# Moving a gate row from the weights of a matmul to its output

**Trace summary.** How to read it: one execution, slowest core, us unless ns; L and a number is a source line. 1 busy time by engine, 2 the same in 40 slices (tenths; PEclk the granted TensorE clock), 3 DMA queues, 4 the chain that set the end, 5 groups by cost and what they waited for, 6 DMA issues and landing times.

```text
span 1789.6 us, 25681 instructions
## 1 busy us (share of the span) xinstructions
PE 1671.6 (93%) x8017; PEld 1374.0 (77%) x8018; DVE 991.1 (55%) x1241; ACT 639.1 (36%) x923; POOL 325.3 (18%) x473
## 2 busy tenths in 40 slices
PE   6899999999996699999379999999999999999997
PEld 2588888988985477787357878888887888888885
DVE  1445445666659765663675673745676754453222
ACT  2511163222313766663404451523453623231110
POOL 0000010121114011011001331322232322122121
PEclk9999999999997798999559999999999999999999
DMA  9654434345546244232436585475759674431210
GB/s 317 221 188 172 173 108 110 92 102 124 102 99 172 89 153 139 88 104 94 165 137 210 197 312 176 177 272 189 265 188 340 219 282 147 164 94 66 69 56 27
DMA packets 141239, 286.39 MB, mean 160 GB/s; under 512 B 13905, under 2 KB 73345, under 8 KB 141185
## 3 DMA queue, kind: packets, MB, share of 16 engines
q1 hardware_dynamic: 111024, 187.07, 32.4%
q0 software_dynamic: 30160, 98.59, 16.1%
HBM read 235.27 MB, written 58.20 MB: 164 GB/s over the span
## 4 chain that ended last, share of the span: by engine, by line
PE 42%; DVE 4%; DMA 3%; issue 2%; DVEq 0%; POOL 0%; ACT 0%; POOLq 0%
PE bank L1338 13%; PE bank L1340 13%; PE bank L1339 13%; PE bank L1333 2%; DMA acc<-out_dram,aidx 1%; PE bank L1398 1%; DVE wi_l L1198 1%; PE bank L1362 1%; DMA out_dram<-acc,sidx 1%; DMA xg<-h_scratch,idx 0%; DVE xT_l L1484 0%; DVE acc L1507 0%; DVE wo_l L1202 0%; DVEq L1186 0%; DMA rb<-in_router_bias_dram 0%
## 5 line engine op out<-in xcount | busy, mean ns | idle before, releaser
L1338 PE MATMUL bank<-wi_h,xT_h 128*128 128x512 f32 x752 | 299.4, 398 | 8.0 <-issue 6.3
L1340 PE MATMUL bank<-wi_h,xT_l 128*128 128x512 f32 x752 | 295.4, 393 | 0.0
L1339 PE MATMUL bank<-wi_l,xT_h 128*128 128x512 f32 x752 | 294.9, 392 | 0.0
L492 PE MATMUL bank<-hT_h,w_h 128*128 128x512 f32 x512 | 203.9, 398 | 0.0
L494 PE MATMUL bank<-hT_h,w_l 128*128 128x512 f32 x512 | 199.7, 390 | 0.0
L493 PE MATMUL bank<-hT_l,w_h 128*128 128x512 f32 x512 | 199.6, 390 | 0.0
L1338 PEld LDWEIGHTS bank<-wi_h,xT_h 128*128 128x128 f32 x752 | 142.6, 190 | 37.5 <-issue 9.2
L1497 DVE SCALAR_TENSOR_TENSOR hid<-gate,w_slot,bank 128x512 f32<-128x512 f32 x47 | 35.1, 746 | 241.6 <-ACT gate L1426 241.6
L1340 PEld LDWEIGHTS bank<-wi_h,xT_l 128*128 128x128 f32 x752 | 142.4, 189 | 30.6
L1339 PEld LDWEIGHTS bank<-wi_l,xT_h 128*128 128x128 f32 x752 | 142.5, 190 | 28.6
L1198 DVE TENSOR_TENSOR wi_l<-wi,wi_h 128x1024 fp32r<-128x1024 f32 x128 | 150.5, 1222 | 12.5 <-ACT wi_h L1216 5.6
(11 more groups left out here) (237 smaller groups left out, 3009.0 us busy)
## 6 DMA issues: line engine op xcount, KB each, us to landing
wi<-in_moe_w_in_dram SPq DMA_DIRECT2D x128, 512.0 KB, 6.1
wo<-in_moe_w_out_dram SPq DMA_DIRECT2D x64, 512.0 KB, 5.6
w1r<-in_conv_w_pw_dram SPq DMA_DIRECT2D x32, 512.0 KB, 4.5
uv<-in_w_ada_dram SPq DMA_DIRECT2D x6, 2048.0 KB, 8.4
ada<-in_w_ada_dram SPq DMA_DIRECT2D x6, 2048.0 KB, 9.0
u_scratch<-misc POOLq DMA_DIRECT2D x32, 256.0 KB, 2.6
uv<-u_scratch SPq DMA_DIRECT2D x64, 128.0 KB, 4.6
out_dram<-uv POOLq DMA_DIRECT2D x16, 512.0 KB, 5.2
```

The costliest lines, as they stand in the source:

```text
L492: pe.matmul(ps, a_h, b_h, start=first, stop=False)
L1338: pe.matmul(ps, a_h, b_h, start=first, stop=False)
L1339: pe.matmul(ps, a_h, b_l, start=False, stop=False)
L1340: return pe.matmul(ps, a_l, b_h, start=False, stop=last)
```

**Old kernel.**

- time, median of 3 runs: 1786.88 us (1786.47 to 1789.91)
- profiled execution, its own time: 1791.32 us
- its span: 1789.6 us
- TensorE (PE) busy: 1671.6 us, 93%
- VectorE (DVE) busy: 991.1 us, 55%
- ScalarE (ACT) busy: 639.1 us, 36%
- GpSimd (POOL) busy: 325.3 us, 18%
- granted clock of TensorE, mean: 0.953

**Task.**

```python
def conv_mixer(h, w_pw1, b_pw1, w_dw, b_dw, ln_g, ln_b, w_pw2, b_pw2):
    a, g = jnp.split(h @ w_pw1 + b_pw1, 2, axis=-1)
    u = a * jax.nn.sigmoid(g)
    u = depthwise_causal_conv(u, w_dw, width=31) + b_dw
    u = layer_norm(u, ln_g, ln_b)
    return jax.nn.silu(u) @ w_pw2 + b_pw2

mods = silu(c) @ w_ada + b_ada                 # one row of 6 x 1024
sh1, sc1, g1, sh2, sc2, g2 = jnp.split(mods, 6)
h = rms_norm(x, norm_mix_g) * (1 + sc1) + sh1
x = x + g1 * conv_mixer(h, ...)
h = rms_norm(x, norm_ffn_g) * (1 + sc2) + sh2
x = x + g2 * grouped_moe(h, ...)               # 16 experts, the best 2 of the best group
```

**Change tried.** GpSimd no longer multiplies the pieces of the second pointwise matrix, and ScalarE rounds them as they come from DRAM. The bias row is no longer multiplied by g1 either. The residual becomes two operations: the product in PSUM times the row g1 into SBUF, which gives the bank back, and then the addition of x in SBUF. The load of the third block of x waits for one step less, since the bias row takes one step less.

```diff
--- before.py
+++ after.py
@@ -78,7 +78,7 @@
             def cb(name, shape, dt=F32, ctx=conv):
                 return sb(name, shape, dt, ctx)
 
-            gb_row = cb("gb_row", [P, D], F32R)
+            b2_hl = cb("b2_hl", [P, D], F32R)
             g1_row = cb("g1_row", [P, D])
             G2_row = cb("G2_row", [P, D])
             sh2_row = cb("sh2_row", [P, D])
@@ -197,7 +197,7 @@
                 vred_done, vacc_done, phase_done = fs("vred_done"), fs("vacc_done"), fs("phase_done")
                 v_in = [fs(f"v_in{r}") for r in range(2)]
                 w2_in = [fs(f"w2_in{i}") for i in range(3)]
-                w2_scaled, w2h_done, w2l_done = fs("w2_scaled"), fs("w2h_done"), fs("w2l_done")
+                y_scaled, w2h_done, w2l_done = fs("y_scaled"), fs("w2h_done"), fs("w2l_done")
                 mean_full, center_done, sq_done, qs_done, var_full = fs("mean_full"), fs("center_done"), fs("sq_done"), fs("qs_done"), fs("var_full")
                 std_done, rstd_done, scale_done, silu_done = fs("std_done"), fs("rstd_done"), fs("scale_done"), fs("silu_done")
                 sh_done, sl_done = fs("sh_done"), fs("sl_done")
@@ -340,7 +340,7 @@
                         elif C < 6:
                             load_ada(sp, C + 6)
                         elif C == 6:
-                            sp.wait_ge(gain_done, 4)
+                            sp.wait_ge(gain_done, 3)
                             load_x(sp, 2)
                         else:
                             sp.wait_ge(mods_row, NPIECE)
@@ -452,11 +452,7 @@
                             store_v(pool, cc - 2)
                         store_u(pool, 2 * (KD + cc))
                         store_u(pool, 2 * (KD + cc) + 1)
-                    for k in range(KD):
-                        if k == 1:
-                            store_v(pool, KD - 2)
-                        pool.wait_ge(w2_in[k % 3], 16 * (k // 3 + 1))
-                        pool.tensor_tensor(w2r[:, k % 3, :], w2r[:, k % 3, :], g1_row[:], ALU.mult).then_inc(w2_scaled, 1)
+                    store_v(pool, KD - 2)
                     for n in range(NT):
                         store_x1(pool, n)
                         store_h2(pool, n)
@@ -547,14 +543,14 @@
                     if h == 0:
                         pe.wait_ge(sl_done, n + 1)
                     if yn >= 2:
-                        pe.wait_ge(x1_half, yn - 1)
+                        pe.wait_ge(y_scaled, yn - 1)
                     cols_h = slice(h * H, (h + 1) * H)
                     for k in range(KD):
                         if yn == 0:
                             pe.wait_ge(w2l_done, k + 1)
                         product(pe, ps_y[h][:], s_h[:, n % TT, k, :], s_l[:, n % TT, k, :], w2_h[:, k, cols_h], w2_l[:, k, cols_h],
                                 k == 0, False)
-                    pe.matmul(ps_y[h][:], ones_hl[:], gb_row[0:LO + 1, cols_h], start=False, stop=True).then_inc(y_full, 1)
+                    pe.matmul(ps_y[h][:], ones_hl[:], b2_hl[0:LO + 1, cols_h], start=False, stop=True).then_inc(y_full, 1)
 
                 def turn_h2(pe, n):
                     pe.wait_ge(h2_done, n + 1)
@@ -679,7 +675,7 @@
                 def w2_hi(act, k):
                     if k == 0:
                         act.wait_ge(a_full, 2 * NC1)
-                    act.wait_ge(w2_scaled, k + 1)
+                    act.wait_ge(w2_in[k % 3], 16 * (k // 3 + 1))
                     act.copy(w2_h[:, k, :], w2r[:, k % 3, :]).then_inc(w2h_done, 1)
 
                 def square_v(act, n):
@@ -938,7 +934,9 @@
                             for r in range(2):
                                 dve.wait_ge(v_out[r], 16 * FP * (4 - r))
                                 dve.wait_ge(v_last[r], 16 * TT)
-                    dve.tensor_tensor(ybuf[:, i, cols_h], ps_y[h][:], xr[n % 2][:, cols_h], ALU.add).then_inc(x1_half, 1)
+                    dve.tensor_tensor(ybuf[:, i, cols_h], ps_y[h][:], g1_row[:, cols_h], ALU.mult).then_inc(y_scaled, 1)
+                    dve.wait_ge(y_scaled, 2 * n + h + 1)
+                    dve.tensor_tensor(ybuf[:, i, cols_h], ybuf[:, i, cols_h], xr[n % 2][:, cols_h], ALU.add).then_inc(x1_half, 1)
 
                 def second_norm(dve, n):
                     i = n % TT
@@ -1009,11 +1007,9 @@
                             dve.wait_ge(mods_row, 8)
                             dve.scalar_tensor_tensor(out=G2_row[:], in0=G2_row[:], scalar=1.0, in1=ng2_row, op0=ALU.add,
                                                      op1=ALU.mult).then_inc(gain_done, 1)
-                            dve.tensor_tensor(b2_row, b2_row, g1_row[:], ALU.mult).then_inc(gain_done, 1)
+                            dve.tensor_copy(b2_hl[:], b2_row).then_inc(gain_done, 1)
                             dve.wait_ge(gain_done, 2)
-                            dve.tensor_copy(gb_row[:], b2_row).then_inc(gain_done, 1)
-                            dve.wait_ge(gain_done, 3)
-                            dve.tensor_tensor(gb_row[LO:LO + 1, :], b2_row[LO:LO + 1, :], gb_row[LO:LO + 1, :].bitcast(F32),
+                            dve.tensor_tensor(b2_hl[LO:LO + 1, :], b2_row[LO:LO + 1, :], b2_hl[LO:LO + 1, :].bitcast(F32),
                                               ALU.subtract).then_inc(gain_done, 1)
                     for cc in range(KD):
                         C, cz = KD + cc, cc - 1
```

**After the run.** The kernel now needs 0.89% less time.

The changed kernel takes 1768.26 us (median of 3, 1768.22 to 1768.86), against 1786.88 us: a ratio of 0.9911, 95% interval 0.9883 to 0.9939. The prediction said 1776.5 us with a range from 1771 to 1783.5; the kernel gained 18.6 us where 10.4 were forecast.

The account below looks back on a forecast made before the run. TensorE was taken to bound both touched stages, with VectorE the pacer in the last depthwise groups. Terms -9.5 - 2.3 + 0.8 + 0.65 gave about -10.5 us, hence 1776.5 us, range 1771 to 1783.5.

Parts of the forecast that it names:

- the depthwise part ends 9.5 us earlier: Last eight depthwise groups: four or five VectorE operations, each stretched 2.2 us beside GpSimd multiplies, shorten; part ends about 9.5 us earlier.
- the last multiply is 2.3 us more: Before ScalarE's rounding of the last second-pointwise row: removing GpSimd's 2.34 us multiply from the wait saves 2.3 us more.
- 21 us of new VectorE work fit into gaps: Second pointwise matrix: 32 added VectorE additions, about 0.65 us each, 21 us in all, fit where VectorE waits.
- 0.8 in the first tiles and 0.65 at the end: Costs of added VectorE work: TensorE waits in the first three tiles, 0.8 us; later hand-over to the experts, 0.65 us.
- The strongest case against the change: Whole pointwise stage: extra VectorE work sets the pace, its 21 us show in full against 12 saved; 1796 us.
- a tile of 17 us: Second pointwise matrix, steady part: TensorE has no gap, and 1.3 us more VectorE work fits in each 17 us tile.
- The gap that the prediction counted on: Before a tile's first residual in the second pointwise matrix: VectorE waits 2.93 us for TensorE, leaving room for added work.

**Why the gain was larger than forecast: what held and what failed.**

The kernel gained 18.6 us in the medians of three executions (1786.88 to 1768.26), and 14.6 us in a later series of more (1785.06 to 1770.49), where 10.4 were forecast. In what follows `T_h` and `T_l` are the high and low parts of the banded matrix of one depthwise group, `w_l` is the low part of a piece of the second pointwise matrix, and `s_l` is the low part of the activations of one tile; VectorE makes them, and the first s_l opens the second pointwise matrix. `glu` is VectorE's last operation of the first pointwise matrix, which serves as a common mark.

**Main cause: GpSimd's multiplies held VectorE up, in the stretch where VectorE paced TensorE.** With eight multiplies of the old length put back into the changed kernel beside the data, so that nothing reads their results, the kernel took 1782.25 us against 1770.49 us: 11.8 of the 14.6 us that lie between the kernels before and after in the same sitting. In the profiles the second pointwise matrix opened 10.6 us later for it (63.9 against 53.2 us from the last glu to the first s_l). The rest of the 11.8 us can be the clock, as that profile also had seven low stretches of it where the changed kernel's had three. A VectorE operation of two SBUF inputs that takes 0.82 us alone took 3.20 us beside a multiply of 2.40 us: it waits for nearly the whole multiply. A reduction, of one SBUF input, kept its 3.8 us. The Trainium skill, "SBUF — State Buffer", section "Who interferes with whom", has this rule: a VectorE instruction with two SBUF inputs contends with a GpSimd instruction that reads SBUF, one with at most one SBUF input outside the two-port modes does not, and the port pair that they share is "an exclusive lock". By that rule, the traces agree, in 0.82 + 2.40 against 3.20 us and in the 3.8 us of the reduction.

**The prediction's step "the depthwise part ends 9.5 us earlier" held.** The last T_l started 9.4 us earlier in the trace (569.73 to 560.33 us), 9.1 if it is counted from the last glu. The sum left out one place where the same thing happened: the addition of two SBUF inputs behind the next reduction took 1.32 us before and 0.43 after, 0.9 us more.

**The step "the last multiply is 2.3 us more" held in the chain.** With one multiply put back ahead of the rounding of the last piece, the second pointwise matrix opened 2.3 us later, and the median rose from 1770.49 to 1775.13 us; 2.3 of these 4.6 us stay unexplained. The two parts do not simply add: in profiles, all multiplies beside the data delayed the stage by 10.6 us (63.9 against 53.2 us from the last glu), and multiplies in the data by 10.8 us (64.0, the kernel with multiplies and two residual operations) and 12.4 us (65.6, the kernel before). Beside the data the last multiply stretches the last w_l (2.47 instead of 1.23 us) in place of making ScalarE wait. So the two steps, 11.8 us together in the sum, measured 12.4 to 12.9 us.

**The step "21 us of new VectorE work fit into gaps" held, and its price was set too high.** The prediction gave 1.45 us (0.8 in the first tiles and 0.65 at the end). The traces show about 0.6 us in the first five tiles (71.71 us against 71.15 with the multiply by g1 left out and one residual operation) and 0.4 us from the last residual to the experts. The kernel before with a second operation in every residual took 1781.60 us against 1782.95, no difference that the interval (0.9975 to 1.0013) resolves. The strongest case against the change, 1796 us with VectorE setting the pace, did not come.

**The step that failed is the reading of "a tile of 17 us" as the steady state, and with it a sum that put the clock at nothing.** A tile takes 15.3 us at full clock. The six tiles of 16.9 us in the profile before each hold a stretch of 3.5 us in which the granted clock is 0.53, the 1.2 GHz level, although TensorE is recorded as busy without a break: 10 matmuls in it, and 17 in the same stretch after. Each costs 1.6 us, and the sum held no term for it, nor did the range. The gap that the prediction counted on was read in such a slow tile as well: VectorE waited 2.93 us for TensorE there, but 1.30 us in a tile at full clock, which was still enough. In the traces the stage from the first to the last residual became 9.1 us shorter, while the new work alone would have made it longer. In the medians the missing term is smaller. By the chain less the price, 12.4 to 12.9 us less about 1.0, some 11.4 to 11.9 us are accounted for, and an estimate of 3 us of the 14.6 and 7 us of the 18.6 is left for the clock and for whatever else differs between executions. The kernel before ran from 1777.24 to 1790.17 us in 39 executions, the changed one from 1766.87 to 1771.83 in 9. Their fastest executions are 10.4 us apart, which happens to be the forecast gain and proves nothing by itself, since the numbers of executions differ.

The Trainium skill, "TensorE: Matmul & The Clock Gate", section "What's actually happening", says that the hardware sets the clock by how busy TensorE has been recently, in windows that do not start with the kernel. No run here shows the windows themselves; the spread of one kernel by 13 us would fit such a rule. The traces show the clock falling while TensorE is recorded as busy throughout, so the busy time of a profile doesn't tell when it falls.

**What stays open** is why the changed kernel has fewer of these stretches. From the first to the last residual the profiles hold 7, 7 and 5 where all eight multiplies stay (the kernel before, multiplies beside the data, and multiplies with two residual operations), and 1 and 3 in the changed kernel, 3 and 7 with one multiply on the last piece, and 4 with no multiply and one residual operation. These are single profiles. The second residual operation isn't enough to keep the clock up: the kernel with the multiplies and two operations ran up to 1790.29 us. Nor is an early start enough: one kernel with both and one multiply on the last piece had seven slow tiles. How the stage falls against the clock's changes may matter, and no run settled what decides it. The further 2.65 us of the experts in the first pair of traces are not due to the change either: with the multiplies left in, two other kernels had 921.7 and 922.0 us there, as little as the changed one (922.95 us).

**What to carry to other kernels.**

Before an elementwise operation is given to GpSimd because it is idle, look at VectorE's durations beside it. If operations of two SBUF inputs come out at their own length plus GpSimd's, the offload can cost the pacer what it seemed to save. Work moved to a stage where VectorE has gaps can be nearly free: here 21 us of it, in place of eight multiplies of about 2.4 us, cost about 1 us. And where tiles of one loop have two lengths in a profile, read the granted clock before the longer one is taken as the steady state, and compare lowest and highest executions beside the medians.

**What the runs showed of the hardware that was not expected.**

- In the pair of 3.20 and 2.40 us, VectorE's operation starts 0.1 us ahead of GpSimd's in the record (535.17 and 535.27) and is still the one that waits. GpSimd is held up as well: its three multiplies from 546.90 us in the kernel before took 8.85 us together, and one alone took 2.34.
- The granted clock fell to the 1.2 GHz level for about 3.5 us in tile after tile, with TensorE recorded as busy. Ahead of each of the six were one matmul of 33 rows (0.5 us) and 16 narrow ones (128x16, 2 us together). They aren't a sufficient cause: the same matmuls stand in the tiles at full clock, at 772.84 us in this kernel and at 690.66 us in the changed one. TensorE's timeline of before:

```profile
689.82 0.50 PE L557 MATMUL bank<-gb_row,ones_hl 33*128 33x512 f32 x1
690.25 1.96 PE L574 MATMUL bank<-rw,h2T 128*128 128x16 f32 x16
...
692.61 0.51 PE L494 MATMUL bank<-w_h,s_l 128*128 128x512 f32 x1
692.92 0.63 PE L492 MATMUL bank<-w_h,s_h 128*128 128x512 f32 x1
```

- The same kernel, unchanged, took from 1777.24 to 1790.17 us in 39 executions. The mean granted clock, listed for 36 of them, lay between 0.953 and 0.961, and was 0.961 in the fastest.
